# MLA attention: values of two heads in turn in two column halves, keys a head ahead, probabilities normalised before queries are turned

### What is the reference?

```python
kv = (ckv_all @ w_ukv).reshape(B, L_all, MLA_H, MLA_NOPE + MLA_V)
s = (jnp.einsum('bqhd,bkhd->bhqk', qn, k_nope) + jnp.einsum('bqhd,bkd->bhqk', qr, k_rope)).astype(jnp.float32)
mask = (qp // CHUNK)[:, None] >= k_chunk[None, :]
p = jax.nn.softmax(jnp.where(mask, s * scale, -jnp.inf), axis=-1).astype(v.dtype)
return jnp.einsum('bhqk,bkhd->bqhd', p, v)
```

### What was edited?

Values are multiplied once per pair, at t = 1 of an even head, the two heads alternating matmul by matmul; the transposed probabilities get three buffers and one regular layout, so that ScalarE copies a step's tiles with one instruction. The query product is split into two halves of 272 columns instead of 512 and 32. The keys of the next pair are multiplied at t = 3 of an even head. On VectorE normalising comes ahead of turning the queries.

```diff
-        pT = sb("pT", [P, 2, sum(SEQ - P * j for j in range(NT - 1))])
-        pTs = sb("pTs", [P, 2, 2, DSEQ])
+        pT = sb("pT", [P, 3, 13, P])
...
+        halves = [slice(0, TOK // 2), slice(TOK // 2, TOK)]
+        split = lambda ap: ap.rearrange("p (a n) -> p a n", a=2)
+        turned_to = lambda b, t: pT[:, b, t:4 * t + 1:3, :]
+        turned_row = lambda b, j: pT[:, b, 4 * j:3 * j + 4, :]
+        own = lambda b, i, rows: pT[0:rows, b, 7 + 3 * i, 0:DSEQ]
...  queries_of, TensorE
-                        nc.tensor.matmul(pre[:, 0, :], m.wq[:, k, h, :], m.cqT[:, k, 0:SEQ], ...)
-                        last = nc.tensor.matmul(pre[:, 1, 0:DSEQ], m.wq[:, k, h, :], m.cqT[:, k, SEQ:TOK], ...)
+                        for a, at in enumerate(halves):
+                            last = nc.tensor.matmul(pre[:, a, 0:TOK // 2], m.wq[:, k, h, :], m.cqT[:, k, at], ...)
...  values, TensorE
-                    pe.wait_ge(pT_ready, NT * (h + 1))
+                    heads = [(h * MV, slice(MV * (h % 2), MV * (h % 2) + MV), h % 3) for h in (2 * pair, 2 * pair + 1)]
+                    pe.wait_ge(pT_ready, NT * (2 * pair + 2))
                     for j in range(NT - 1):
-                        nc.tensor.matmul(po[at, 0, j * P:SEQ], m.v[:, j, c:c + MV], pT[:, b, row(j):row(j + 1)], ...)
+                        for c, at, b in heads:
+                            nc.tensor.matmul(po[at, 0, j * P:SEQ], m.v[:, j, c:c + MV], turned_row(b, j), ...)
...  order on TensorE
-                    if t == 0 and h % 2 and h + 1 < MH:
-                        keys_of((h + 1) // 2)
                     if t == 1 and h + 1 < MH:
                         queries_of(h + 1)
+                    if t == 3 and h % 2 == 0 and h + 2 < MH:
+                        keys_of(h // 2 + 1)
                     transposes(i)
-                    if t == 1 and h:
-                        values(h - 1)
-                values(MH - 1)
+                    if t == 1 and h and h % 2 == 0:
+                        values(h // 2 - 1)
+                values(HALF - 1)
...  turned_round, ScalarE
-                        for j in range(t + 1):
-                            at = row(j) + (t - j) * P
-                            last = nc.scalar.copy(pT[:, h % 2, at:at + P], pt[:, i % 2, j, :])
+                        nc.scalar.copy(turned_to(h % 3, t), pt[:, i % 2, 0:t + 1, :]).then_inc(pT_ready, 1)
...  order on VectorE
                         maxima(i + 2)
-                    if t == 0 and h % 2 and h + 1 < MH:
-                        keep_keys((h + 1) // 2)
+                    if i + 1 < steps:
+                        normalise(i + 1)
                     if t == 1 and h + 1 < MH:
                         turn_queries(h + 1)
-                    if i + 1 < steps:
-                        normalise(i + 1)
+                    if t == 3 and h % 2 == 0 and h + 2 < MH:
+                        keep_keys(h // 2 + 1)
```

More of the change, by code:

```diff
@@ L2438, in phase_mla_attend @@
         cut = lambda j: key_cols(j).stop - key_cols(j).start
-        row = lambda j: sum(SEQ - P * i for i in range(j))
+        turned_to = lambda b, t: pT[:, b, t:4 * t + 1:3, :]
+        turned_row = lambda b, j: pT[:, b, 4 * j:3 * j + 4, :]
+        own = lambda b, i, rows: pT[0:rows, b, 7 + 3 * i, 0:DSEQ]
         with nc.Block() as block:
@@ L2467, in queries_of @@
                     for k in range(QR // P):
-                        nc.tensor.matmul(pre[:, 0, :], m.wq[:, k, h, :], m.cqT[:, k, 0:SEQ], start=k == 0, stop=k == QR // P - 1)
-                        last = nc.tensor.matmul(pre[:, 1, 0:DSEQ], m.wq[:, k, h, :], m.cqT[:, k, SEQ:TOK], start=k == 0, stop=k == QR // P - 1)
+                        for a, at in enumerate(halves):
+                            last = nc.tensor.matmul(pre[:, a, 0:TOK // 2], m.wq[:, k, h, :], m.cqT[:, k, at], start=k == 0, stop=k == QR // P - 1)
                     last.then_inc(q_done, 1)
@@ L2491, in transposes, with values @@
                     last.then_inc(t_done, 1)
-                def values(h):
-                    c, at, b = h * MV, slice(MV * (h % 2), MV * (h % 2) + MV), h % 2
-                    pe.wait_ge(pT_ready, NT * (h + 1))
-                    if h % 2 == 0 and h:
-                        pe.wait_ge(oh_ready, h // 2)
-                        pe.wait_ge(ol_ready, h // 2)
-                    for j in range(NT - 1):
[L2500 to L2504, removed]
+                def values(pair):
+                    heads = [(h * MV, slice(MV * (h % 2), MV * (h % 2) + MV), h % 3) for h in (2 * pair, 2 * pair + 1)]
+                    pe.wait_ge(pT_ready, NT * (2 * pair + 2))
+                    if pair:
+                        pe.wait_ge(oh_ready, pair)
+                        pe.wait_ge(ol_ready, pair)
+                    for j in range(NT - 1):
+                        for c, at, b in heads:
+                            nc.tensor.matmul(po[at, 0, j * P:SEQ], m.v[:, j, c:c + MV], turned_row(b, j), start=j == 0, stop=j == NT - 2)
+                    for c, at, b in heads:
+                        nc.tensor.matmul(po[at, 1, 0:DSEQ], m.v[:, NT - 1, c:c + MV], own(b, 0, P), start=True, stop=False)
+                    for c, at, b in heads:
+                        last = nc.tensor.matmul(po[at, 1, 0:DSEQ], m.v[0:DSEQ, NT, c:c + MV], own(b, 1, DSEQ), start=False, stop=True)
+                    last.then_inc(o_done, 1)
                 keys_of(0)
@@ L2536, in keep_queries @@
                     act.wait_ge(q_done, h + 1)
-                    nc.scalar.activation(qT[0:NOPE, h % 2, :], flat[0:NOPE, 0:TOK], ACT.Copy, scale=QW ** -0.5).then_inc(q_nope, 1)
+                    nc.scalar.activation(split(qT[0:NOPE, h % 2, :]), pre[0:NOPE, :, 0:TOK // 2], ACT.Copy, scale=QW ** -0.5).then_inc(q_nope, 1)
                 def turned_round(i):
@@ L2541, in turned_round @@
                     act.wait_ge(t_done, i + 1)
-                    if t == 0 and h >= 2:
-                        act.wait_ge(o_done, h - 1)
+                    if t == 0 and h >= 3:
+                        act.wait_ge(o_done, (h - 1) // 2)
                     if t < NT - 1:
-                        for j in range(t + 1):
-                            at = row(j) + (t - j) * P
-                            last = nc.scalar.copy(pT[:, h % 2, at:at + P], pt[:, i % 2, j, :])
-                    else:
-                        nc.scalar.copy(pTs[:, h % 2, 0, :], pt[:, i % 2, 0, 0:DSEQ])
-                        last = nc.scalar.copy(pTs[0:DSEQ, h % 2, 1, :], pt[0:DSEQ, i % 2, 1, 0:DSEQ])
-                    last.then_inc(pT_ready, 1)
+                        nc.scalar.copy(turned_to(h % 3, t), pt[:, i % 2, 0:t + 1, :]).then_inc(pT_ready, 1)
+                    else:
+                        nc.scalar.copy(own(h % 3, 0, P), pt[:, i % 2, 0, 0:DSEQ])
+                        nc.scalar.copy(own(h % 3, 1, DSEQ), pt[0:DSEQ, i % 2, 1, 0:DSEQ]).then_inc(pT_ready, 1)
                 def out_hi(pair):
-                    act.wait_ge(o_done, 2 * pair + 2)
+                    act.wait_ge(o_done, pair + 1)
                     nc.scalar.copy(oh[:, pair, :], po_flat[:, 0:TOK]).then_inc(oh_ready, 1)
@@ L2588, in turn_queries @@
                     dve.wait_ge(q_done, h + 1)
-                    nc.vector.tensor_tensor(turned[64:96, :], flat[64:96, 0:TOK], rope[64:96, :], ALU.mult)
-                    ch(nc.vector.tensor_tensor(qT[64:96, h % 2, :], flat[96:128, 0:TOK], rope[96:128, :], ALU.mult))
+                    nc.vector.tensor_tensor(split(turned[64:96, :]), pre[64:96, :, 0:TOK // 2], split(rope[64:96, :]), ALU.mult)
+                    ch(nc.vector.tensor_tensor(split(qT[64:96, h % 2, :]), pre[96:128, :, 0:TOK // 2], split(rope[96:128, :]), ALU.mult))
                     nc.vector.tensor_tensor(qT[64:96, h % 2, :], turned[64:96, :], qT[64:96, h % 2, :], ALU.add).then_inc(q_rope, 1)
```

### What did one profiled run look like?

One profiled execution on the slowest core, in us unless ns is written; L12 is line 12 of the kernel. 1 busy time (PEld: TensorE's weight loads), 2 busy tenths in 40 slices (PEclk: granted clock), 3 DMA queues, 4 the chain that ended last, 5 costly groups with the idle time before them and its releaser, 6 DMA issues. The chain is left out here.

```text
span 2484.5 us, 33518 instructions
## 1 busy us (share of the span) xinstructions
PE 2023.5 (81%) x13432; PEld 1655.3 (67%) x13432; DVE 1588.6 (64%) x1740; ACT 1295.6 (52%) x1517; POOL 240.8 (10%) x324
## 2 busy tenths in 40 slices
PE   2689786765847999999995388998749999999990
PEld 1679774665846888888884244556738888888870
DVE  0345106554656888889893514664467888888873
ACT  1233612223126777777773443443237777777763
POOL 0123120210001101010100000000010101010100
PEclk7789898887878999999998589999869999999995
DMA  9167550001236999999995431002438999999964
GB/s 334 40 251 282 187 200 7 6 6 74 94 117 240 361 366 375 373 379 381 365 360 194 172 131 38 1 1 87 151 135 329 372 364 367 366 368 365 373 252 172
DMA packets 160045, 561.27 MB, mean 226 GB/s; under 512 B 33757, under 2 KB 39930, under 8 KB 126738
## 3 DMA queue, kind: packets, MB, share of 16 engines
q1 hardware_dynamic: 137938, 538.78, 58.6%
q0 software_dynamic: 21952, 20.32, 2.4%
HBM read 557.58 MB, written 50.70 MB: 245 GB/s over the span
## 5 line engine op out<-in xcount | busy, mean ns | idle before, releaser
L2004 DVE TENSOR_TENSOR ex_wl<-ring,ex_wh 128x2048 fp32r<-128x2048 f32 x384 | 867.7, 2288 | 111.3 <-ACT ex_wh L1959 111.3
L1959 ACT CAST ex_wh<-ring 128x2048 fp32r<-128x2048 f32 x384 | 712.5, 1910 | 0.0
L240 PE MATMUL ex_p<-ex_wh,ex_xh 128*128 128x512 f32 x1024 | 414.3, 405 | 8.3 <-DVE ex_xl L2009 8.3
L240 PE MATMUL ex_p<-ex_wl,ex_xh 128*128 128x512 f32 x1024 | 402.4, 393 | 0.0
L240 PE MATMUL ex_p<-ex_wh,ex_xl 128*128 128x512 f32 x1024 | 401.4, 392 | 0.0
L240 PEld LDWEIGHTS ex_p<-ex_wh,ex_xh 128*128 128x128 f32 x1024 | 194.3, 190 | 46.0 <-DVE ex_xl L2009 9.9
L240 PEld LDWEIGHTS ex_p<-ex_wl,ex_xh 128*128 128x128 f32 x1024 | 193.8, 189 | 42.8
L240 PEld LDWEIGHTS ex_p<-ex_wh,ex_xl 128*128 128x128 f32 x1024 | 194.5, 190 | 36.8
L240 PE MATMUL ex_py<-ex_wh,ex_gh 128*128 128x512 f32 x512 | 199.4, 389 | 2.8 <-DVE ex_gl L2025 2.8
L240 PE MATMUL ex_py<-ex_wl,ex_gh 128*128 128x512 f32 x512 | 199.7, 390 | 0.0
L240 PE MATMUL ex_py<-ex_wh,ex_gl 128*128 128x512 f32 x512 | 199.2, 389 | 0.0
(11 more groups left out here) (419 smaller groups left out, 3683.8 us busy)
## 6 DMA issues: line engine op xcount, KB each, us to landing
ring<-in_moe_w SPq DMA_DIRECT2D x384, 1024.0 KB, 7.2
ring<-in_ada_w SPq DMA_DIRECT2D x24, 2048.0 KB, 12.1
ring<-in_ab_w_in SPq DMA_DIRECT2D x7, 2048.0 KB, 10.2
mod<-mod SPq DMA_DIRECT2D x16, 512.0 KB, 7.6
cb_y<-yrow SPq DMA_DIRECT2D x16, 512.0 KB, 9.3
xres<-x SPq DMA_DIRECT2D x12, 512.0 KB, 3.2
x<-xres SPq DMA_DIRECT2D x12, 512.0 KB, 8.9
ring<-in_ab_w_out SPq DMA_DIRECT2D x2, 2048.0 KB, 11.5
```

The source lines that it names most:

```text
L240: ins = nc.tensor.matmul(out, a, b, start=first and n + m == 0, stop=last and n == len(terms) - 1 and m == 2)
L1959: nc.scalar.copy(part(wh, u), g.view(base + u)).then_inc(hi_ready, 1)
L2004: nc.vector.tensor_tensor(part(wl, u), g.view(base + u), part(wh, u).bitcast(F32), ALU.subtract).then_inc(lo_ready, 1)
```

### What were the times without the change?

| what | value |
|---|---|
| time before, median of 3 | 2486.87 us (2484.47 to 2487.61) |
| profiled execution: time | 2486.33 us |
| profiled execution: span | 2484.5 us |
| mean granted TensorE clock over the span | 0.90 of full |
| TensorE busy | 2023.5 us (81%) |
| VectorE busy | 1588.6 us (64%) |
| ScalarE busy | 1295.6 us (52%) |
| stretch 1598 to 1624 us: TensorE / VectorE / ScalarE busy | 24.52 / 16.49 / 12.40 of 26.00 us |
| granted clock and transfers in that stretch | 1.00, 1 GB/s |

### Faster or slower?

New time over old: 0.9965, so close to no change.

| | before | after |
|---|---|---|
| median of the runs | 2488.39 us (2482.87 to 2503.51) | 2480.60 us (2476.45 to 2493.01) |
| span of the profiled execution | 2484.5 us | 2478.8 us |
| attention phase, from its first scores to its last subtraction for the output | 1509.05 to 1710.26 us, 201.2 us | 1507.67 to 1702.92 us, 195.3 us |

After to before is 0.9965, with a 95% interval of 0.9948 to 0.9981: faster by 0.35%, about 8.7 us, half of what was forecast. In the profiled executions the span is 5.7 us shorter, and the phase accounts for it: it is 5.9 us shorter.

The account below looks back on a forecast made before the run. The attention phase was taken as bound by TensorE's own matmuls plus a few waits on VectorE; -20 (values) - 5 (queries) - 4 (normalising) + 13 (uncovered turning) gave -16 to -17 us: 2470 us, range 2459 to 2481.

Parts of the forecast that it names:

- Values, 20 us: Attention phase: both heads' values side by side in two column halves, a pair about 2.7 us instead of 5.2, 20 us saved.
- Queries in even halves, about 5 us: Query product, attention phase: a step of the inner dimension falls from 1.08 to about 1.0 us, saving 3.5, perhaps 6 us.
- Normalising ahead of turning, 4 us: VectorE, attention phase: normalising first removes a short wait in heads that have values, about 4 us in all.
- Turning no longer covered by values, 13 us lost: Every second head: TensorE waits for VectorE's 2.2 us turning of queries, about 1.7 us a pair, 13 us given back.
- Keys a head ahead, counted as nothing: Attention phase: removes a wait of 5.9 us, but the 1.7 us copy delays the next probabilities, so nothing counted.
- The sum at the full clock: Attention phase terms together: -20 - 5 - 4 + 13, a gain of 16 to 17 us.

### Why was the prediction right in its direction and wrong in its size?

The main cause of the small gain is TensorE's clock. The change saves about what was forecast as long as the clock stays up, but it leaves TensorE idle for two longer stretches in each pair of heads, and after several of them the granted clock fell from 1.00 to 0.50. With those stretches filled by matmuls whose results nobody reads, and nothing else altered, the kernel took 2465.5 us, and the ratio to before went from 0.9965 to 0.9917. The difference of the ratios is 0.0048, 12 us. In the attention phase of the profiled executions it is 10.9 us (195.3 against 184.4).

The forecast was 2470 us, a gain of 16 to 17; measured were 8.7. That the 2480.6 us still lie just inside the forecast range of 2459 to 2481 is luck: no term of the sum had the clock in it. Point by point:

- **Values, 20 us: right.** Two column halves were forecast to work side by side, from another phase that alternates four column strips. A pair's values hold TensorE for 2.62 us instead of twice 2.61. With the alternation alone undone the kernel took 2505.5 us and its attention phase 19.1 us more. Without the overlap the change would have made the kernel slower by 0.8%.
- **Queries in even halves, about 5 us: right.** The query product was split into two halves of 272 columns instead of 512 and 32. From its first matmul to the transposes behind it TensorE takes 2.75 us (1599.57 to 1602.32) instead of 3.17 (1615.11 to 1618.28), both at the full clock; sixteen times 0.42 is 6.7 us.
- **Normalising ahead of turning, 4 us: right.** Before, TensorE waited sixteen times for some 0.3 us until the probabilities were normalised, 4.6 us in all; these waits are gone, though three of 0.42 to 0.70 us at the end of the phase are new.
- **Turning no longer covered by values, 13 us lost: right at the full clock.** While VectorE turns the queries of the next head (the rotary embedding), TensorE has no values to multiply in every second head. There it stands idle for 1.27 us before the next head's scores and 0.55 us before the transposes behind them, 1.82 us against 1.7 forecast; seven times that is 12.7 us.
- **Keys a head ahead, counted as nothing: a small miss.** The keys' copy on VectorE made TensorE wait seven times 0.84 us, 5.9 us in all. Now the probabilities queue behind that copy, and the wait is 0.74 us once and 1.38 us six times, 9.0 us in all, so 3.1 us are lost. The six are those in which VectorE also subtracts for the output, 0.72 us, between the copy and the probabilities; the forecast did not see that the two would meet.
- **The sum at the full clock: right.** With the time lost to the lower clock taken off, the phase is 16.2 us shorter than before (196.1 against 179.9 us), which is what the terms added up to.
- **The step that failed** is that every term was taken at the full clock, and the idle time that the change adds was priced at its own length alone, 13 us. It also brought the clock down: summed from the granted clock, the phase lost 15.4 us of TensorE time to the lower level, where the kernel before had lost 5.1 us, all of it ahead of 1528 us. The difference of 10.3 us is what the forecast lacked. The forecast had the row for it, a clock of 1.00 in a stretch with TensorE busy for 24.52 of 26 us, and did not ask whether that would hold. The trace of the kernel before also had a sign of it: behind an idle stretch of 2.32 us at 1521 us the granted clock was 0.50 from 1524 to 1526.

The waits themselves as the cause of the missing gain are ruled out: in the kernel with fillers the next scores start 1.82 us after the transposes ahead of the wait, against 1.81 us without them, and the wait behind the copy of the keys is as long as it was too. The Trainium skill, page "TensorE: Matmul & The Clock Gate", section "HAM oscillation — how this bites in real kernels", describes a kernel in which waits of about 3 to 5 us for transfers, between groups of matmuls, bring the clock down again and again. The trace agrees in the repetition, with six separate drops from 1520 us on, but here waits of 1.27 and 1.38 us for VectorE were enough.

Open: why some idle stretches bring a drop and others do not. The clock fell behind the copy of the keys at 1546 us but not at 1598, and behind the turning at 1580 but not at 1604. Either stretch can bring one: with only the stretch behind the turning filled, both drops that were left came behind the copy of the keys, and with only that one filled, all five came behind the turning. Filling only the stretch behind the keys gained nothing (2478.7 us), filling only the one behind the turning gave 2473.2 us, with an interval too wide to tell the two shares apart by the times.

### What carries over to other kernels?

When a change takes work off a TensorE that was almost always busy, ask where it will now stand idle, and read the granted clock of that stretch before and after: new waits of about a microsecond cost more than their length here. A quick test is to occupy the wait with matmuls that nobody reads; if the time falls and the granted clock stays up, the clock was the cost. Useful work moved into the gap might be better still; no run here tried that. When an instruction is moved on an engine, look at what else that engine does at the new place: the copy of the keys met the subtraction for the output there, and the wait grew from 0.84 to 1.38 us. Alternating two matmuls of 64 output columns between the column halves doubled their rate here, but the order matters: the same matmuls, one half after the other, gained nothing.

### What was not expected of the hardware?

The clock fell in a phase in which TensorE was still busy for about 23 of 26 us, and adding work made the kernel faster by about 12 us (0.9917 of the time before instead of 0.9965). The drops were not the same in every pair of one execution, although the program is.
